# Chosen start offsets, modulo 128 bytes, for the tiles of rounded halves in a two-block network kernel

## The diff under test

A helper puts an unused tile ahead of a tile so that it starts at a given offset modulo 128 bytes. By the sizes in the program, the offsets of the tiles (modulo 128) go as follows; the order and number of instructions stay the same, but for the place at which five small columns are put.

| tiles | before | after |
| --- | --- | --- |
| block 1: x halves | 0 | 0 |
| block 1: first slot of weights | 96 | 0 |
| block 1: lead tiles, also second slot | 96 | 64 |
| block 1: branch halves, output weights | 96 | 0 |
| block 2: x halves | 96 | 64 |
| block 2: first slot of weights | 96 | 64 |
| block 2: second slot of weights | 96 | 32 |
| block 2: branch halves | 96 | 64 |
| block 2: output weights (`out`) | 0 | 64 |

```diff
+LINE = 128
-    def sb(self, ctx, name, shape, dt=F32):
+    def sb(self, ctx, name, shape, dt=F32, start=None):
+        if start is not None:
+            gap = (start - (self.nc.sbuf_base + 31) // 32 * 32) % LINE
+            if gap:
+                self.n += 1
+                ctx.enter_context(self.nc.sbuf_tensor(f"gap_{self.n}", [P, gap // 4], F32))
         self.n += 1
         return ctx.enter_context(self.nc.sbuf_tensor(f"{name}_{self.n}", shape, dt))
...
-        self.w_hi, self.w_lo = (c.sb(ctx, x, [P, 2, KT // 2, P], F32R) for x in ("lead_hi", "lead_lo"))
+        self.w_hi, self.w_lo = (c.sb(ctx, x, [P, 2, KT // 2, P], F32R, start=64) for x in ("lead_hi", "lead_lo"))
...
-    def __init__(self, c, ctx, merged, slots=SLOTS, with_banks=True, second=None):
+    def __init__(self, c, ctx, merged, slots=SLOTS, with_banks=True, second=None, starts=(0, 0)):
...
-        first = [c.sb(ctx, x, [P, KT, P], F32R)[:] for x in ("w_hi", "w_lo")]
+        first = [c.sb(ctx, x, [P, KT, P], F32R, start=starts[0])[:] for x in ("w_hi", "w_lo")]
         if second is None:
-            second = [c.sb(ctx, x, [P, KT, P], F32R)[:] for x in ("w_hi", "w_lo")]
+            second = [c.sb(ctx, x, [P, KT, P], F32R, start=starts[1])[:] for x in ("w_hi", "w_lo")]
...
-        self.y_hi, self.y_lo = (c.sb(ctx, x, [P, 2, S], F32R) for x in ("y_hi", "y_lo"))
-        self.b_hi, self.b_lo = (c.sb(ctx, x, [P, 2, P], F32R) for x in ("b_hi", "b_lo"))
+        self.y_hi, self.y_lo = (c.sb(ctx, x, [P, 2, S], F32R, start=start) for x in ("y_hi", "y_lo"))
+        self.b_hi, self.b_lo = (c.sb(ctx, x, [P, 2, P], F32R, start=start) for x in ("b_hi", "b_lo"))
...
-            x_hi, x_lo = c.sb(whole, "x_hi", [P, KT, S], F32R), c.sb(whole, "x_lo", [P, KT, S], F32R)
+            x_hi, x_lo = (c.sb(whole, x, [P, KT, S], F32R, start=0) for x in ("x_hi", "x_lo"))
             names = ("d_gn_w", "d_gn_b", "d_w0", "d_a0", "d_k_k", "d_k_a", "d_r_k")
-            col = {n: c.sb(whole, n, [P, 2]) for n in names}
+            col = {n: c.sb(whole, n, [P, 2]) for n in names[:2]}
...
+            col.update({n: c.sb(whole, n, [P, 2]) for n in names[2:]})
...
-                halves = BranchHalves(c, ctx, stream, stream.tiles[merge_c[0]].unit)
+                halves = BranchHalves(c, ctx, stream, stream.tiles[merge_c[0]].unit, 0)
...
-        self.w_hi, self.w_lo = (c.sb(ctx, x, [P, KT, 512], F32R) for x in ("out_hi", "out_lo"))
+        self.w_hi, self.w_lo = (c.sb(ctx, x, [P, KT, 512], F32R, start=start) for x in ("out_hi", "out_lo"))
...
-        o = OutputRows(c, ctx, stream, merged, x_hi, x_lo, raw, 0.5)
+        o = OutputRows(c, ctx, stream, merged, x_hi, x_lo, raw, 0.5, 64)      # layer_end, block 2
...
-        o = OutputRows(c, ctx, stream, merged, x_hi, x_lo, raw, 0.5)
+        o = OutputRows(c, ctx, stream, merged, x_hi, x_lo, raw, 0.5, 0)       # block_end, block 1
...
-        x_hi, x_lo = c.sb(outer, "x_hi", [P, KT, S], F32R), c.sb(outer, "x_lo", [P, KT, S], F32R)
-        stream = Stream(c, outer, merged, with_banks=False)
-        halves = BranchHalves(c, outer, stream, 0)
+        x_hi, x_lo = (c.sb(outer, x, [P, KT, S], F32R, start=64) for x in ("x_hi", "x_lo"))
+        stream = Stream(c, outer, merged, with_banks=False, starts=(64, 32))
+        halves = BranchHalves(c, outer, stream, 0, 64)
```

More of the change, by code:

```diff
@@ L1701, with __init__ @@
 class BranchHalves:
-    def __init__(self, c, ctx, stream, first):
+    def __init__(self, c, ctx, stream, first, start):
         self.c, self.nc, self.stream, self.first = c, c.nc, stream, first
-        self.y_hi, self.y_lo = (c.sb(ctx, x, [P, 2, S], F32R) for x in ("y_hi", "y_lo"))
-        self.b_hi, self.b_lo = (c.sb(ctx, x, [P, 2, P], F32R) for x in ("b_hi", "b_lo"))
+        self.y_hi, self.y_lo = (c.sb(ctx, x, [P, 2, S], F32R, start=start) for x in ("y_hi", "y_lo"))
+        self.b_hi, self.b_lo = (c.sb(ctx, x, [P, 2, P], F32R, start=start) for x in ("b_hi", "b_lo"))
         self.y_rounded, self.b_rounded, self.split = (c.held_sem(x) for x in ("y_rounded", "b_rounded", "b_split"))
@@ L2993, with __init__ @@
     ORDER = [0, 1, 2, 3, 4, 8, 9, 5, 10, 11, 6, 12, 13, 7, 14, 15]
-    def __init__(self, c, ctx, stream, merged, hi, lo, raw, scale):
+    def __init__(self, c, ctx, stream, merged, hi, lo, raw, scale, start):
         self.c, self.nc, self.merged, self.hi, self.lo, self.raw, self.scale = c, c.nc, merged, hi, lo, raw, scale
```

## What the kernel has to compute

```python
# first block
p = _split_in(x @ w_in[l])
...
ys = jnp.stack([ya, yb, yc, yd], axis=2)
gates = jax.nn.sigmoid(p["gate"].reshape(bsz, seq, N_BRANCHES, D_MODEL))
merged = jnp.sum(gates * jnp.einsum('bsnc,ncd->bsnd', ys, w_branch[l]), axis=2)
x = _layer_norm(DN_ALPHA * x + merged @ w_out[l], ln_g[l, 0], ln_b[l, 0])
y = _moe(x, ...)
x = _layer_norm(DN_ALPHA * x + y, ln_g[l, 1], ln_b[l, 1])
...
# second block, two layers
h = rmsnorm(x, norm_pre[l])
... = split_cols(h @ w_in[l])
...
for n, yb in enumerate((y_hg, y_cf, y_sc, y_at, y_mem)):
    term = jax.nn.sigmoid(h @ w_gate[l, n]) * (yb @ w_branch[l, n])
    merged = term if merged is None else merged + term
x = x + rmsnorm(merged @ w_out[l], norm_post[l])
```

## Where the time went without the edit

| what | value |
| --- | --- |
| time, median of 3 | 2388.99 us (2387.0 to 2389.29) |
| span of the profiled execution | 2382.1 us, mean granted clock 0.947 |
| PE busy | 2211.4 us (93%) |
| DVE busy / ACT busy | 1343.2 us (56%) / 905.9 us (38%) |
| granted clock in 566 to 571 us, 2186 to 2191 us, 2348 to 2356 us | 1.00 in each |
| starts of 22 stream matmuls of the second block, 2186.21 to 2190.97 us | 21 steps in 4.76 us |

### Its profile

How to read it: one execution, slowest core, us unless ns; L and a number is a source line. 1 busy time by engine, 2 the same in 40 slices (tenths; PEclk the granted TensorE clock), 3 DMA queues, 4 the chain that set the end, 5 groups by cost and what they waited for, 6 DMA issues and landing times. The chain is left out here.

```text
span 2382.1 us, 30191 instructions
## 1 busy us (share of the span) xinstructions
PE 2211.4 (93%) x11296; PEld 1664.2 (70%) x11296; DVE 1343.2 (56%) x2389; ACT 905.9 (38%) x1527; POOL 135.8 (6%) x159
## 2 busy tenths in 40 slices
PE   7798998999996999997999889999989998999997
PEld 5587765756775666654776678788767776788886
DVE  2643446866446565544445676864445457778544
ACT  4420233133233776654333423232334334233223
POOL 0000002300000333320000000000000000000000
PEclk8785999999997999997999999999989999999999
DMA  6220332221325899966322123223333221232313
GB/s 182 75 76 29 100 95 67 69 91 63 109 89 212 331 365 361 366 237 217 118 81 63 45 77 110 84 89 117 117 113 100 54 84 45 76 133 72 101 49 115
DMA packets 219181, 296.45 MB, mean 124 GB/s; under 512 B 48925, under 2 KB 183277, under 8 KB 210809
## 3 DMA queue, kind: packets, MB, share of 16 engines
q1 hardware_dynamic: 213914, 286.09, 35.7%
q0 software_dynamic: 5120, 8.40, 1.1%
HBM read 283.12 MB, written 22.07 MB: 128 GB/s over the span
## 5 line engine op out<-in xcount | busy, mean ns | idle before, releaser
L1551 PE MATMUL acc<-x_hi,w_hi 128*128 128x512 f32 x1432 | 578.2, 404 | 18.2 <-DVE w_lo L1502 14.9
L1552 PE MATMUL acc<-x_lo,w_hi 128*128 128x512 f32 x1432 | 565.6, 395 | 0.0
L1553 PE MATMUL acc<-x_hi,w_lo 128*128 128x512 f32 x1432 | 564.8, 394 | 0.0
L1472 ACT CAST w_hi<-raw 128x1024 fp32r<-128x1024 f32 x179 | 186.8, 1045 | 616.7 <-PE acc L1553 583.6
L1502 DVE TENSOR_TENSOR w_lo<-raw,w_hi 128x1024 fp32r<-128x1024 f32 x173 | 211.5, 1224 | 292.3 <-ACT w_hi L1472 288.8
L1551 PEld LDWEIGHTS acc<-x_hi,w_hi 128*128 128x128 f32 x1432 | 273.2, 191 | 82.8 <-DVE w_lo L1502 15.9
L1553 PEld LDWEIGHTS acc<-x_hi,w_lo 128*128 128x128 f32 x1432 | 272.6, 190 | 59.8
L1552 PEld LDWEIGHTS acc<-x_lo,w_hi 128*128 128x128 f32 x1432 | 273.5, 191 | 58.2 <-issue 2.2
L1165 DVE TENSOR_TENSOR w_lo<-wgu,w_hi 128x1024 fp32r<-128x1024 f32 x128 | 150.9, 1220 | 61.4 <-ACT w_hi L1123 61.0
L1123 ACT CAST w_hi<-wgu 128x1024 fp32r<-128x1024 f32 x128 | 127.8, 1046 | 38.6 <-DMA wgu<-in_moe_w_up 32.6
L1096 PE MATMUL ps<-wd,y 128*64 128x512 f32 x256 | 116.7, 598 | 0.7 <-DVE y L1181 0.7
(11 more groups left out here) (562 smaller groups left out, 3410.3 us busy)
## 6 DMA issues: line engine op xcount, KB each, us to landing
raw<-in_w_in SPq DMA_DIRECT2D x60, 1024.0 KB, 5.5
raw<-in_w_gate SPq DMA_DIRECT2D x40, 1024.0 KB, 5.3
wgu<-in_moe_w_gate SPq DMA_DIRECT2D x32, 1024.0 KB, 7.7
wgu<-in_moe_w_up SPq DMA_DIRECT2D x32, 1024.0 KB, 10.9
wd<-in_moe_w_down SPq DMA_DIRECT2D x32, 1024.0 KB, 5.2
raw_b<-in_w_branch SPq DMA_DIRECT2D x56, 256.0 KB, 2.7
room<-in_w_out SPq DMA_DIRECT2D x3, 2048.0 KB, 8.2
y_t<-in_w_out SPq DMA_DIRECT2D x3, 2048.0 KB, 10.4
```

The costliest lines, as they stand in the source:

```text
L1472: self.nc.scalar.copy(self.w_hi[n % 2], self.weights(n)).then_inc(self.rounded, 1)
L1551: pe.matmul(acc, hi, tile.hi[:, k, :], start=(k == 0), stop=False)
L1552: pe.matmul(acc, hi, tile.lo[:, k, :], start=False, stop=False)
L1553: mm = pe.matmul(acc, lo, tile.hi[:, k, :], start=False, stop=(k == KT - 1))
```

## A guess before measuring

TensorE, 93% busy, was taken to bound the kernel. Block 1's streams -10.5 us, output projections -1.9 us, block 2's second slot +10.8 us and its output matmuls +0.6 us gave about -1 us; predicted 2386 us, range 2368 to 2402.

## Timing with the edit

Run time stayed within half a per cent, up by 0.41%.

| | kernel before | changed kernel |
| --- | --- | --- |
| time, median | 2389.14 us (2387.0 to 2391.83, 4 runs) | 2399.11 us (2397.62 to 2401.18, 4 runs) |
| ratio to before | 1 | 1.0041 (95%: 1.0026 to 1.0055) |
| span of the profiled execution | 2382.1 us, clock 0.947 | 2395.8 us, clock 0.946 |

The changed kernel is slower by 0.4%, about 10 us. The rest of the page hardly moves: the same 30191 instructions, DVE busy 1343.2 us in both, ACT 905.8 against 905.9 us, the same bytes. PE is busy 2224.2 us against 2211.4 us, 12.8 us more, and the span is 13.7 us longer.

The account below looks back on a forecast made before the run.

Parts of the forecast that it names:

- The bound, and that only the step from start to start can change: Whole kernel: TensorE bounds it at 93% busy; with no instruction added, only the step between matmul starts can change.
- That the old trace already shows two steps, 226.7 and 233.3 ns, by the pair of offsets: Blocks 1 and 2, clock 1.00: equal offsets take 226.7 ns, x at 0 with weights at 96 takes 233.3 ns.
- That a second slot at 32 against 64 turns slow, +10.8 us: Block 2 streams: half of 3 x 1086 = 1629 matmuls turn slow, with x at 64, adding 10.8 us.
- That offsets 64 apart are as good as equal: All pairs of tiles: offsets differing by 64 cost 226.7 ns, like equal ones; the prediction called this a guess.
- The size of block 1's gain: Block 1: 346 stream matmuls a line and 184 on lead tiles, three lines, 1590 in all, get fast, -10.5 us.
- That the other tiles of block 2 stay as they are: Block 2: slowdowns counted only for the second slot, +10.8 us, and half the 192 output matmuls on the ring, +0.6 us.
- The sum: Whole kernel: -10.5, -1.9, +10.8 and +0.6 us together about -1 us, time within 0.2% (chance 0.37).
- The strongest way to slower: A difference of 64, or a start at 64 or 32, costs 6.6 ns: block 2 +25 us, block 1 -12 us, 2402 us.
- The rule by which the forecast reasoned: Matmul operands: offsets equal or differing by 64 cost 226.7 ns; those differing by 32 or 96 cost 6.6 ns more.

## Review

### Why the prediction was wrong

**The main cause.** The kernel splits each float32 operand into two parts of type fp32r, `hi` and `lo`. Most long matmuls of this kernel multiply moving activations (512 columns) by a stationary weight tile; what one costs is the step from its start to the next one's. That step comes down to 226.7 ns only where the moving and the stationary tile start at the same offset modulo 256 bytes. Of the seven other differences tried (the multiples of 32), six gave means of 232.7 to 234.0 ns. Weights stand in two slots used in turn. The change put the second slot of block 2 96 bytes off the activations, where both had started alike before: its 1758 steps went from 227.3 to 233.9 ns, 11.6 us. The tiles near it lost 3.8 us more, all that got quick gave back only 6.2 us, and the kernel went from 2389.1 to 2399.1 us (9.2 us of the 10.0 are in these steps). With that one number set back to the activations' offset the kernel took 2385.9 us against 2389.6 us before, and the slot was at 227.3 ns again. (This also moved all tiles behind the slot, of which the `out` tiles, the weights of the output projection, turned slow, about +1.1 us.)

**The steps that failed** are three: that offsets 64 bytes apart are as good as equal (and with it that agreement modulo 128 is what counts), the size of block 1's gain, and that nothing else in block 2 changes. Point by point:

- *The bound, and that only the step from start to start can change.* Right. Instructions, bytes and the busy times of DVE and ACT stayed, PE's rose by 12.8 us. Read by busy time alone the matmuls overlap (390 to 400 ns each), and the step has to be taken from their starts. The moved tiles feed more than the three of four matmuls that were named: 6000 of the 7002 with 512 columns.
- *That the old trace already shows two steps, 226.7 and 233.3 ns, by the pair of offsets.* Right: the difference is one of addresses, not of the stage, the clock (1.00 in each stretch compared) or another engine's work. With all of block 2's stream moved to 32 the quick step stayed, so 32 is not slow in itself (and pairs that both lay at 64, 128 or 224 modulo 256 had means of 227.5, 227.8 and 227.4 ns).
- *That a second slot at 32 against 64 turns slow, +10.8 us.* Right in kind; measured +11.6 us, as 1758 steps and not 1629 use it. It came out right although the rule behind it is wrong (see below): 96 apart modulo 128 was here 96 apart modulo 256.
- *That offsets 64 apart are as good as equal.* This step failed; it was marked a guess. The lead tiles, which serve as second slot in part of block 1, went from 32 bytes below the activations' offset to 64 above it (modulo 256) and kept 233.2 ns over 580 steps. The forecast had 552 of them, 3.6 us of its gain. The old trace holds pairs of tiles that differ by 0, 32 and 224 bytes modulo 256, none by 64 or 128: it could say nothing of 64, nor tell agreement modulo 128 from agreement modulo 256.
- *The size of block 1's gain.* Forecast -10.5 us in 1590 matmuls; measured -3.9 us. Beside the lead tiles, the count was off: block 2 was counted from 1200 us, but its first tiles run before that, so 294 matmuls that were quick already stood in block 1's term. And a mended slot saved 5.4 ns a step and not 6.6. Equal pairs are not quick at once: with all starts of a block equal modulo 256, lead tiles included, the first nine steps after other matmuls took 230.4 ns in block 1, all later ones 226.7, and the slots' mean was 227.8 ns as in the changed kernel. The 6.6 ns were the difference of two stretches that had settled.
- *That the other tiles of block 2 stay as they are.* This failed too, and is 3.2 us. Behind a slow tile the next quick ones don't start at the quick step: the first slot went from 227.5 to 228.3 ns (+1.4 us), the branch products from 227.3 to 230.5 ns (+1.5 us), and the output matmuls on slot weights from 227.0 to 231.5 ns, +0.9 us where +0.6 was forecast for the half of them in the second slot. With the second slot mended, first slot and branch products were back at 227.4 and 227.2 ns.
- *The sum.* Forecast -1 us; the steps say -5.0 us in block 1 and +14.2 us in block 2, together +9.2, the medians +10.0. Of the 10.2 us between forecast and steps, 6.6 are block 1's streams and 3.2 the tiles behind slow ones. The stated 2386 us lies 2 us under what the sum gives. The time was inside the range by luck: its upper end came from a case that did not happen. Slower was held the least likely, 0.23.
- *The strongest way to slower*, all of block 2 slow, 2402 us, did not happen: half of its stream did. The kernel with both of block 2's slots 128 bytes off shows what it costs, 2401.9 us.

The rule by which the forecast reasoned, agreement modulo 128 (or 64), is itself wrong. With everything in block 1 at 0 modulo 128, its slots went from 227.8 back to 232.7 ns, since the activations lay at 128 and the weights at 0 modulo 256. With all starts of a block equal modulo 256 the kernel took 2382.0 us (0.9964 of the kernel before, 0.9947 to 0.998), and with only block 2's slots moved 128 bytes from there 2401.9 us. The changed kernel asked for offsets modulo 128 and had by chance equal ones modulo 256 in block 1's slots (128, as the activations) and in block 2's first slot and `out` tiles (64, as the activations); they ran at 227.8, 228.3 and 227.2 ns.

What stays open is the mechanism below the rule. It fits the numbers that two streams of reads, the moving columns and the next weights, disturb each other unless they fall into one rhythm. When only the weights of every third matmul differed by 96 bytes, all three steps of each trio were long (233.0, 231.5, 232.5 ns); and a tile behind a slow one needs some matmuls until it has the quick step. But the reads themselves aren't in the trace, so this is argued and not shown. The Trainium skill, page "TensorE: Matmul & The Clock Gate", section "Step-by-step: what each phase is for", says that TensorE reads the moving operand and the weights through two independent ports, so that loading the next weights takes no read bandwidth from the running matmul. The runs here show steps of 227 to 234 ns that depend on the difference of just these two addresses. Whether the reads disturb each other all the same, or something else depends on that difference, isn't shown.

### What to carry to other kernels

Where a kernel is bound by long float32r matmuls (512 columns is all that was tried here), put the moving and the stationary tiles at the same start modulo 256 bytes, and look at full addresses: a gap put in for one tile moves all behind it, and may mend or break pairs that nobody touched. Take the step between starts, at equal granted clock, as the measure; 6 ns of 227 are easily taken for noise, but the two slots of this kernel's second block, 128 bytes off, cost 20 us of 2382. When a rule is read from a trace, list the cases that the trace doesn't hold; the terms that rest on those are the ones that need a wider range. And a step read from a settled stretch is less than what the average matmul takes.

### What the runs showed of the hardware that was not expected

All steps under 260 ns from one matmul on fp32r `hi` or `lo` tiles to the next, in the traces of all eight kernels that were run (without block 2 of the kernel in which only the `lo` weights were moved, where offsets are mixed; with the experts' matmuls, whose tiles always start alike), by the start of the stationary tile less that of the moving one, modulo 256:

| difference, bytes | steps | mean, ns |
| --- | --- | --- |
| 0 | 32903 | 227.7 |
| 32 | 176 | 233.3 |
| 64 | 2169 | 233.3 |
| 96 | 1695 | 233.9 |
| 128 | 5499 | 232.7 |
| 160 | 96 | 234.0 |
| 192 | 192 | 229.6 |
| 224 | 1394 | 233.3 |

Differences of 256, 512 and 768 bytes modulo 1024 are among those of 0 and are as quick: 227.9, 227.3 and 227.7 ns, against 227.7 for 0. The row of 192 comes only from 48 matmuls of block 1's output projection, on lead tiles, in each of four kernels, with means from 226.9 to 232.3 ns by operand; whether that difference is milder was not tried. A tile of equal offsets behind a slow one starts slow: in the changed kernel the first six steps of one took 1.39 us, 231.7 ns,

```profile
2211.94 0.40 PE L1558 MATMUL acc<-x_hi,w_hi 128*128 128x512 f32 x1
...
2213.33 0.39 PE L1558 MATMUL acc<-x_hi,w_hi 128*128 128x512 f32 x1
```

and its last thirteen, from 2214.25 to 2217.20 us, 2.95 us, 226.9 ns. Behind small matmuls it is the same: with all starts equal modulo 256, the first nine steps after them took 230.4 ns in block 1 and all later ones 226.7. So a pair of equal offsets needs several matmuls until it is quick.
